# Runs of four instead of two: the order of matmuls in the gate, up, query and key tiles

### Which function is being tuned?

```python
def swiglu(h, w_in, w_out):
    gate, up = jnp.split(h @ w_in, 2, axis=-1)
    return (jax.nn.silu(gate) * up) @ w_out

x = x + 0.5 * swiglu(rms_norm(x, norm), w_in, w_out)        # six times; w_in is 1024 x 5632
...
q = (h @ w_cq).reshape(bsz, seqlen, CROSS_HEADS, CROSS_HEAD_DIM)
k = (mem_n @ w_ck).reshape(bsz, mlen, CROSS_HEADS, CROSS_HEAD_DIM)
```

### What does the change do?

In both helpers the step of the inner loop goes from two to four: four matmuls of 512 columns stand in a row, then the four of 256 columns with the same k. The set of instructions, their operands and the semaphores stay.

```diff
                     for part, first in ((0, 0), (0, 4), (1, 0), (1, 4)) if fresh is None else ((0, 0), (1, 0), (0, 4), (1, 4)):
-                        for k0 in range(first, first + 4, 2):
+                        for k0 in range(first, first + 4, 4):
                             if halves and part == 0 and k0 % 4 == 0:
                                 pe.wait_ge(lo_ready if k0 else first_lo, n + 1)
-                            for k in range(k0, k0 + 2):
+                            for k in range(k0, k0 + 4):
                                 if fresh is not None and part == 0:
                                     pe.wait_ge(xlo_ready, fresh * KC + k + 1)
...
-                            for k in range(k0, k0 + 2):
+                            for k in range(k0, k0 + 4):
                                 w = k * 256 + part * P
                                 last = pe.matmul(PS[:, bank + part, 0:S], w_lo[:, slot, w:w + P], xT_hi[:, k, :],
                                                  start=False, stop=k == KC - 1, skip_group_check=True)
```

### What does the profiler show before the change?

The page is one execution under the profiler, slowest core; times in us unless marked ns, Lnnn a source line. Parts: engine busy times, 40 slices in busy tenths (PEclk is TensorE's granted clock), DMA queues, the critical chain, the costliest instruction groups (busy, mean ns, idle before and its releaser), DMA issues.

```text
span 1845.8 us, 28457 instructions
## 1 busy us (share of the span) xinstructions
PE 1829.0 (99%) x11524; PEld 1619.8 (88%) x11524; DVE 1303.4 (71%) x1510; ACT 979.5 (53%) x1338; POOL 168.1 (9%) x190
## 2 busy tenths in 40 slices
PE   9999999999999999999999999999999999999998
PEld 7888999999898888888889888888889969898886
DVE  7875688777567765886685777577758787567763
ACT  6654465565455554554464655445544575455542
POOL 1200000133010001200120100000000004010000
PEclk9999999999999999999999999999999999999999
DMA  7555444434445554655454555555555504535553
GB/s 290 214 205 178 166 171 160 149 135 167 156 157 186 186 200 162 214 197 183 165 181 156 181 185 184 198 184 187 183 197 174 197 10 183 183 117 205 190 197 114
DMA packets 45720, 325.07 MB, mean 176 GB/s; under 512 B 5293, under 2 KB 5429, under 8 KB 6560
## 3 DMA queue, kind: packets, MB, share of 16 engines
q1 hardware_dynamic: 44208, 316.56, 47.7%
q0 software_dynamic: 1248, 6.77, 1.1%
q10 hardware_dynamic: 144, 0.00, 0.0%
HBM read 322.26 MB, written 1.06 MB: 175 GB/s over the span
## 4 chain that ended last, share of the span: by engine, by line
PE 91%; DVE 6%; ACT 1%; issue 1%; POOL 0%; DMA 0%; POOLq 0%; DVEq 0%; SPq 0%; ACTq 0%
PE PS L715 25%; PE PS L777 13%; PE PS L720 13%; PE PS L782 6%; PE PS L586 5%; PE PS L587 5%; PE PS L588 5%; PE PS L815 4%; PE PS L820 2%; DVE w_lo L2129 2%; PE PS L838 1%; PE PS L837 1%; PE PS L842 1%; PE PS L883 1%; PE PS L865 1%; DVE xT L2152 1%
## 5 line engine op out<-in xcount | busy, mean ns | idle before, releaser
L2129 DVE TENSOR_TENSOR w_lo<-raw,w_hi 128x2048 fp32r<-128x2048 f32 x295 | 681.6, 2313 | 247.0 <-ACT w_hi L1451 246.9
L715 PE MATMUL PS<-xT,w_hi 128*128 128x512 f32 x2096 | 660.0, 396 | 2.4 <-DVE arena L2313 1.9
L1451 ACT ACTIVATE w_hi<-raw 128x2048 fp32r<-128x2048 f32 x295 | 563.7, 1911 | 157.2 <-PE PS L588 88.4
L720 PEld LDWEIGHTS PS<-xT,w_lo 128*128 128x128 f32 x2096 | 393.7, 188 | 93.0
L720 PE MATMUL PS<-xT,w_lo 128*128 128x256 f32 x2096 | 411.8, 278 | 0.0
L715 PEld LDWEIGHTS PS<-xT,w_hi 128*128 128x128 f32 x2096 | 319.5, 189 | 3.2 <-DVE arena L2313 2.1
L777 PE MATMUL PS<-more_hidden,w_hi 128*128 128x512 f32 x480 | 150.8, 395 | 0.0
L1553 ACT ACTIVATE arena<-PS 128x512 f32<-128x512 f32 x66 | 39.4, 597 | 162.1 <-PE PS L720 162.1
L777 PE MATMUL PS<-mT,w_hi 128*128 128x512 f32 x384 | 120.6, 395 | 0.0
L586 PE MATMUL PS<-xT,w_hi 128*128 128x256 f32 x400 | 114.3, 286 | 0.3 <-DVE w_lo L2129 0.3
L587 PE MATMUL PS<-xT,w_hi 128*128 128x256 f32 x400 | 113.2, 283 | 0.0
(11 more groups left out here) (360 smaller groups left out, 3227.1 us busy)
## 6 DMA issues: line engine op xcount, KB each, us to landing
raw<-weights SPq DMA_DIRECT2D x299, 1024.0 KB, 4.8
arena<-mems POOLq DMA_DIRECT2D x5, 1024.0 KB, 5.7
x<-x_in SPq DMA_DIRECT2D x1, 1024.0 KB, 7.0
out<-x SPq DMA_DIRECT2D x4, 256.0 KB, 2.9
both<-toep POOLq DMA_DIRECT2D x1, 512.0 KB, 3.9
arena<-toep POOLq DMA_DIRECT2D x1, 512.0 KB, 4.5
con<-consts SPq DMA_DIRECT2D x1, 498.0 KB, 13.3
arena<-dtw SPq DMA_DIRECT2D x1, 256.0 KB, 13.3
```

The source lines that it names most:

```text
L715: pe.matmul(PS[:, bank + part, :], w_hi[:, slot, w:w + P], xT[:, k].rearrange("p a b -> p (a b)"), start=k == 0, stop=False, skip_group_ch ...
L720: last = pe.matmul(PS[:, bank + part, 0:S], w_lo[:, slot, w:w + P], xT_hi[:, k, :], start=False, stop=k == KC - 1, skip_group_check=True)
L1451: act.activation(w_hi[:, slot, :], raw[:, raw_slot, :], ACT.Copy).then_inc(hi_ready, 1)
L2129: dve.tensor_tensor(w_lo[:, slot, :], raw[:, raw_slot, :], w_hi[:, slot, :], ALU.subtract).then_inc(lo_ready, 1)
```

### How fast was the old version?

| | us |
|---|---|
| median of 3 runs | 1848.72 |
| the runs | 1848.80, 1848.72, 1846.97 |
| the profiled execution | 1847.64 |
| its span, first to last instruction | 1845.8 |

### What did the forecast say?

The prediction took PE, busy 99% of the span, and its distances between matmul starts as the bound. 620 groups at 1.5 ns more, fresh tiles at nothing: 1847.64 + 1.0 = 1848.6 us, range 1845.0 to 1854.0.

### Faster or slower?

The edit hardly moved the run time (+0.29%).

Measured: 1853.3 us (median of 8 runs, 1852.45 to 1854.3) against 1847.92 us (8 runs, 1846.92 to 1849.16) for the kernel before. The ratio is 1.0029, 95% interval 1.0020 to 1.0037: slower by 5.4 us, 3.7 to 6.8 by the interval. The forecast was 1848.6 us and no measurable change. The result lies in its range, on the side that had the chance of 0.25. The profiled execution took 1853.89 us, its span is 1852.1.

What follows compares the result with a forecast made beforehand.

Steps and rivals of the forecast that it cites:

- PE's distances alone decide: Gate and up tiles: time is the number of matmuls times the distance between starts; PE busy 106.00 of 106.00 us.
- 1 ns in a group is about 0.6 us: 620 groups of eight matmuls (L715, L815): 1 ns in a group is 0.62 us in the time.
- no wait takes the place of another: PE's waits: about 11 us of 1845.8 in all; no other engine is late in a way that matters.
- four A behind B take 0.93 us: Start of four 512 column matmuls (A) behind 256 column ones (B): 0.93 or 0.92 us; leaned to 0.93.
- The fresh tiles: First tile after a norm, four places: earlier waits for low parts cost nothing, covered by DVE; uncovered 0.8 us.
- I take the middle of 1.392 and 1.397: Every group: about 1.395 us against 1.3934, 1 to 2 ns more, 620 x 1.5 ns = 1 us.
- the term of 0.467 for four B: Four 256 column matmuls in each group: 0.467 us, the mean of three entries behind two 512 column ones.
- the runs settle between the seams and pay in full each time: Rival, every group: 0.93 + 0.48 us, 1.40 to 1.41, 4 to 10 us slower, 1851.6 to 1858; chance 0.22.
- Seams are the cost: Rival, switches of width in every group: halving them gains 2.4 us, 1845.2, at most 1842.8; chance 0.20.
- Order makes no difference: Rival, all matmuls: each costs its columns plus a constant wherever it stands, 1847.6 us; chance 0.12.

Runs made afterwards that it cites:

- A alone: The change with the low weights against both halves of the activations, so that all matmuls have 512 columns: 2103.92 us in one run.
- One and one: Kernel before, with single 512 and 256 column matmuls alternating in every tile that is not fresh: 1851.22 us, ratio 1.0017.
- the mixtures of twos and ones: Kernel before with AABBABAB or AABABABB for AABBAABB (A 512, B 256 columns), fresh tiles kept: 1856.12 and 1857.98 us.
- the second sixteens: Kernel before, sixteen 512 then sixteen 256 column matmuls, fresh tiles kept, `mid()` after as many matmuls as before: 1848.97 us, ratio 1.0003.
- the first sixteens: Kernel before, sixteen 512 then sixteen 256 column matmuls, fresh tiles kept, `mid()` up to eight matmuls later: 1853.32 us, ratio 1.0025.

### Why the prediction failed where it did

**Right:** that PE's distances alone decide (PE busy for 106.00 of 106.00 us in both), that 1 ns in a group is about 0.6 us, that no wait takes the place of another, and that four A behind B take 0.93 us. The fresh tiles cost next to nothing, in the way told. DVE and PE in that tile, after the change:

```profile
541.84 2.82 DVE L2129 TENSOR_TENSOR w_lo<-raw,w_hi 128x2048 fp32r<-128x2048 f32 x1
...
541.28 1.19 PE L715 MATMUL PS<-xT,w_hi 128*128 128x512 f32 x4
...
544.18 0.50 PE L612 MATMUL PS<-con,both 128*128 128x1 f32 x4
544.72 1.20 PE L715 MATMUL PS<-xT,w_hi 128*128 128x512 f32 x4
```

The four A that catch up with DVE take 1.19 instead of 1.09, a stop of 0.10 and not the 0.18 of a restart. The next tile's wait of 0.17 is gone in exchange: its first A starts 0.04 us after the sums end, and 0.06 us behind the low weights (541.84 + 2.82 = 544.66), the same 0.06 as before (543.87 behind 543.81). Leaving these tiles as they were gave nothing back.

**Wrong: the step "I take the middle of 1.392 and 1.397", and in it the term of 0.467 for four B.** For the four A the prediction leaned to 0.93, which is what they take (0.929); the middle gave 1 to 2 ns of that away. For the four B it took 0.467, the mean of three entries. In the changed kernel four B take 0.48 and 0.47 in turn, 0.474 on average, 7 ns more. Together these are the 8 ns between 1.395 and 1.4032. These entries could not give the price of the new order: in the earlier trace rows as in the earlier trace rows the B stand behind A A, and no row of before has four B behind four A. The prediction itself said that what comes before decides, and used that for the A; for the B it took a mean.

The rival "the runs settle between the seams and pay in full each time" had the direction and the place. Its reason, that the last two of four B return nothing, holds in every other group: there they stand at 0.12 (0.48 for four), and in the groups between they still return a little (0.47). Its price was 9.8 ns a group, near the lower end of 1.40 to 1.41, and 576 groups pay it: 5.6 us. Its chance of 0.22 was too low. That its 1.40 came out so closely is in part luck: the 0.48 of the earlier trace rows is a reading of rounded starts, the starts in the trace give 0.472, and the B of the changed kernel stand behind another run. By the same rounding the settled A of the earlier trace rows came out as 0.2264 instead of 0.2267, and the four seams of today as 8 ns instead of 6.6.

**Seams are the cost** fell: half as many turns at 16.5 ns are dearer than twice as many at 3.3. **Order makes no difference** fell too: the same eight matmuls took from 1.387 to some 1.41 us. The Trainium skill's page "TensorE: Matmul & The Clock Gate", section "Back-to-back issue gap", gives an isolated matmul N / 2.4 + 2.5 ns, its columns and a constant, without a term for its neighbours. As an estimate it makes 0.216 us of 512 columns. The runs here bear out the form where all matmuls are of one width, though with 0.2267 us each in "A alone", and not where widths alternate; the measurement decides.

The chip runs against each other, per eight matmuls and per turn:

| runs of | us for eight | over the floor, ns a turn | median over before, us |
|---|---|---|---|
| one | 1.387 or 1.413 | 0 or 7 | 2.5 |
| two (before) | 1.393 | 3.3 | - |
| three | 1.398 | 7.8 | 2.9 |
| four (the change) | 1.403 | 16.5 | 5.4 |
| eight | 1.397 | 20 | 2.6 |
| sixteen | 1.392 | 20 | 0.2 |

The rows for eight and sixteen are those with `mid()` at its old place. None of the orders beats two and two by what can be measured.

### What carries over to other kernels?

Where matmuls of two widths alternate and TensorE never waits, read the distance of starts over a long stretch and sort the entries into a run by what stands ahead of them, before any mean is taken: a price read behind another neighbour is the price of another order, and where no entry has the neighbour that the change makes, the rows don't hold the price. Longer runs of one kind are not cheaper as such; here the time per matmul first rises with the length of the run and falls again only when the turns become few. When an order is changed, look also at what is issued between its pieces, since work for another engine that moves by one run can cost more than the order gives.

### What did the runs show of the hardware that was not expected?

- **The price of a change of width grows with the runs around it** and stops at some 20 ns for a turn there and back (3.3, 7.8, 16.5, 20, 20 for runs of two, three, four, eight, sixteen). What in TensorE keeps the pace for several matmuls, and whether the weight load beside each of them has a part in it, these traces don't show.
- **One and one has two rhythms**, 0.3467 and 0.353 us a pair, for the same code. What in a stop chooses between them, and why the mixtures of twos and ones are slower than either, was not found.
- **Half clock behind one stop.** In the changed kernel PE's longest wait (1.80 us) ends at 756.16. The granted clock is still 1.00 for the 1.1 us behind it, and then the windows view shows 3.4 us at the 1.2 GHz level:

```profile
756.16:757.30 1.14, 1.14 (x6) 0.97 (x7) 1.14 (x1) 0.00 (x0) 0.63 (x1) 1.00 0.48 57
757.50:760.90 3.40, 3.40 (x13) 2.98 (x13) 3.40 (x4) 2.81 (x3) 0.00 (x0) 0.52 0.66 275
```

In the profiled execution of before the wait of 1.9 us ends at 754.43, and the clock is 1.00 from there to 760.90:

```profile
754.43:760.90 6.47, 6.47 (x37) 5.67 (x38) 6.40 (x7) 3.33 (x4) 0.63 (x1) 1.00 0.60 205
```

The timeline of the changed kernel has it as one slow run of four:

```profile
756.16 1.19 PE L715 MATMUL PS<-xT,w_hi 128*128 128x512 f32 x4 [1.80 <-DVE arena L2313]
...
757.90 1.91 PE L715 MATMUL PS<-xT,w_hi 128*128 128x512 f32 x4
```

It comes in some executions and not in others, with the same stop: it is there in each profiled execution whose mean granted clock was 0.997, and in none of those with 0.998 (the two at 0.996 have it, and more). The times follow: of the change's 8 runs the four at 0.997 took 1853.69 to 1854.3 us, the others 1852.45 to 1852.9. In the 33 runs of the kernel before beside the second sixteens, the medians at the two clocks are 1849.26 and 1847.49, 1.8 us apart, and the stretch costs 1.6. At equal clock the change loses about 5 us (1852.87 against 1847.49, and 1854.03 against 1849.26). In the profiled execution of the first sixteens, with its wait of 4.0 us, the stretch is longer too: PE runs for 5.3 us at half clock, and a run that should have taken 3.82 us takes 6.38.
